# Expert weights: a 24th place, pairs chosen by rounds, and three of eight pairs loaded by GpSimd's queue

**Trace summary.** The page is one execution under the profiler, slowest core; times in us unless marked ns, Lnnn a source line. Parts: engine busy times, 40 slices in busy tenths (PEclk is TensorE's granted clock), DMA queues, the critical chain, the costliest instruction groups (busy, mean ns, idle before and its releaser), DMA issues.

```text
span 1588.2 us, 17742 instructions
## 1 busy us (share of the span) xinstructions
PE 1436.8 (90%) x7499; PEld 1017.2 (64%) x7499; DVE 582.2 (37%) x885; ACT 554.4 (35%) x713; POOL 672.7 (42%) x185
## 2 busy tenths in 40 slices
PE   8999999999999999999999999999986676666667
PEld 7877788877887778887788888978732121121112
DVE  4522423336352242333753877758510010010001
ACT  6356444333535644434345335474310000000001
POOL 6846587665784658786647674010000000000000
PEclk9999999999999999999999999989997788787778
DMA  8534457598553445659725444013989999999997
GB/s 294 186 115 151 159 170 232 182 321 288 185 185 117 148 159 171 230 202 342 278 90 179 144 147 147 1 67 135 420 360 429 428 429 428 428 428 428 428 428 298
DMA packets 114443, 395.37 MB, mean 249 GB/s; under 512 B 5543, under 2 KB 9444, under 8 KB 100412
## 3 DMA queue, kind: packets, MB, share of 16 engines
q1 hardware_dynamic: 112364, 388.70, 65.7%
q0 software_dynamic: 1456, 4.49, 0.8%
q10 hardware_dynamic: 544, 1.05, 0.2%
HBM read 393.16 MB, written 1.05 MB: 248 GB/s over the span
## 4 chain that ended last, share of the span: by engine, by line
PE 77%; DMA 19%; DVE 2%; ACT 1%; issue 1%; SPq 0%; DVEq 0%; ACTq 0%
PE psum L2253 18%; PE psum L2255 18%; PE psum L2254 18%; PE psum L1219 8%; DMA ring<-in_w_e_gate 6%; DMA ring<-in_w_e_down 6%; DMA ring<-in_w_e_up 6%; PE psum L1130 2%; PE psum L2406 1%; PE psum L1071 1%; PE psum L2433 1%; PE psum L2297 1%; PE psum L994 1%; PE psum L2482 1%; DMA hT<-in_w_e_up 1%; PE psum L1237 1%
## 5 line engine op out<-in xcount | busy, mean ns | idle before, releaser
L649 POOL TENSOR_TENSOR ring_lo<-ring,ring_hi 128x2048 fp32r<-128x2048 f32 x118 | 538.9, 4574 | 230.5 <-ACT ring_hi L629 230.4
L2255 PE MATMUL psum<-ring_hi,hT_hi 128*128 128x512 f32 (+2 forms) x912 | 352.6, 387 | 0.0
L2254 PE MATMUL psum<-ring_lo,hT_hi 128*128 128x512 f32 (+2 forms) x912 | 351.9, 386 | 0.0
L629 ACT ACTIVATE ring_hi<-ring 128x2048 fp32r<-128x2048 f32 (+1 forms) x127 | 239.9, 1889 | 318.8 <-DMA ring<-in_w_down 108.6
L2253 PE MATMUL psum<-ring_hi,hT_lo 128*128 128x512 f32 (+2 forms) x880 | 348.4, 396 | 0.4
L1219 PE MATMUL psum<-arena 128*32 128x512 f32 x792 | 238.4, 727 | 83.0 <-DMA arena<-in_w_e_gate 35.0
L1219 PE MATMUL psum<-ring,arena 128*32 128x512 f32 x720 | 202.0, 714 | 38.9 <-DMA ring<-in_w_e_down 11.7
L2255 PEld LDWEIGHTS psum<-ring_hi,hT_hi 128*128 128x128 f32 x912 | 171.2, 188 | 34.9
L2254 PEld LDWEIGHTS psum<-ring_lo,hT_hi 128*128 128x128 f32 x912 | 171.7, 188 | 31.0
L2253 PEld LDWEIGHTS psum<-ring_hi,hT_lo 128*128 128x128 f32 x880 | 165.4, 188 | 40.3 <-issue 6.6
L1219 PEld LDWEIGHTS psum<-arena 128*32 128x32 f32 x792 | 50.8, 129 | 188.5 <-issue 70.0
(11 more groups left out here) (457 smaller groups left out, 1806.0 us busy)
## 6 DMA issues: line engine op xcount, KB each, us to landing
ring<-in_w_in SPq DMA_DIRECT2D x59, 1024.0 KB, 5.2
ring<-in_w_up SPq DMA_DIRECT2D x32, 1024.0 KB, 5.6
ring<-in_w_down SPq DMA_DIRECT2D x32, 1024.0 KB, 5.5
arena<-in_w_e_up SPq DMA_DIRECT2D x15, 2048.0 KB, 24.6
ring<-in_w_e_down SPq DMA_DIRECT2D x15, 2048.0 KB, 17.5
arena<-in_w_e_down SPq DMA_DIRECT2D x13, 2048.0 KB, 22.0
ring<-in_w_e_gate SPq DMA_DIRECT2D x12, 2048.0 KB, 19.2
arena<-in_w_e_gate SPq DMA_DIRECT2D x12, 2048.0 KB, 25.0
```

The costliest lines, as they stand in the source:

```text
L629: act.activation(slot_hi(u)[:, 0:c, :], slot(u)[:, 0:c, :], ACT.Copy).then_inc(hi_sb, 1)
L649: eng.tensor_tensor(slot_lo(u)[:, 0:c, :], slot(u)[:, 0:c, :], slot_hi(u)[:, 0:c, :].bitcast(F32), ALU.subtract).then_inc(done, 1)
L2254: pe.matmul(dst, hi(k0 + k), w_lo, start=False, stop=False)
L2255: last = pe.matmul(dst, hi(k0 + k), w_hi, start=False, stop=stop and k == nk - 1)
```

**Timings so far.**

- time, median of 3: 1586.12 us
- the profiled execution's own time: 1590.06 us
- its span: 1588.2 us
- PE busy: 1436.8 us (90%)
- POOL busy: 672.7 us (42%)
- chain that ended last: PE 77%, DMA 19%, DVE 2%
- queue 1 (hardware_dynamic): 388.70 MB, 65.7% of 16 engines
- queue 0 (software_dynamic): 4.49 MB, 0.8%

**Task.**

```python
def ec_moe(x, w_router, w_e_gate, w_e_up, w_e_down):
    B, T, D = x.shape
    cap = CAP_FACTOR * T // N_EXPERTS
    aff = jax.nn.softmax((x @ w_router).astype(jnp.float32), axis=-1)
    g, idx = lax.top_k(aff.transpose(0, 2, 1), cap)
    xs = jax.vmap(lambda xb, ib: xb[ib])(x, idx)
    a = jnp.einsum('becd,edf->becf', xs, w_e_gate)
    u = jnp.einsum('becd,edf->becf', xs, w_e_up)
    y = jnp.einsum('becf,efd->becd', jax.nn.silu(a) * u, w_e_down) * g[..., None].astype(x.dtype)
    return jax.vmap(lambda yb, ib: jnp.zeros((T, D), x.dtype).at[ib.reshape(-1)].add(yb.reshape(-1, D)))(y, idx)
...
        h_l = modulate(rmsnorm(x, norm2[l]), sh2, sc2)
        x = x + g2[:, None, :] * ec_moe(h_l, w_router[l], w_e_gate[l], w_e_up[l], w_e_down[l])
```

**Change tried.**

- A 24th place, R + 15, made of three parts (1024, 512 and 512 columns): arena columns 0 to 1023, a table of consts, and a widened silu_c. Its unit comes in three transfers. The gate's row, which lay in the first part, is now built in group 0 in part of hT, from a column gate_col and matmuls with the identity.
- The order in which the first units are loaded (EX_ORDER) is set apart from the order in which they are used (EX_FIRST). The eight pairs lie on places whose units are used in the same or the next rounds. Every later load is a pair, up to unit 183.
- The first two of the later pairs are loaded as four halves of units each, EX_PARTS; the first halves wait for the second quarter of TensorE's first round.
- The pairs that go to ring places (4, 5), (2, 3) and (6, 7) are issued by GpSimd, in its software queue, each with the same wait for its place as before, and TensorE waits for them on semaphores of their own.
- Two fillers (keep_busy) are set otherwise, and the matmuls of the router's shift row are 128 columns wide instead of 16.

```diff
-EX_FIRST = [R + 14, R + 3, R, R + 2, R + 1, R + 4, R + 11, R + 6, R + 5, R + 7, 0, 4, R + 8, R + 9, 1, 5, R + 10, 2, 6, 3, 7, R + 12, R + 13]
+EX_FIRST = [R + 1, R + 2, R + 3, R + 4, R + 14, R + 6, R + 8, R + 5, R + 9, R + 10, 0, 1, R + 7, R, 4, 5, 2, 3, 6, 7, R + 11, R + 12, R + 13, R + 15]
+EX_ORDER = [EX_FIRST.index(s) for s in (R + 14, R + 3, R, R + 1, R + 2, R + 4, R + 15, R + 11, R + 5, R + 6, R + 7, 0, 4, R + 8, R + 9,
+                                        1, 5, R + 10, 2, 6, 3, 7, R + 12, R + 13)]
 NF = len(EX_FIRST)
-PAIRS = [(R + 2, R + 3), (R + 11, R + 6), (R + 8, R + 9), (0, 1), (4, 5), (R + 10, R + 1), (2, 3), (6, 7)]
+PAIRS = [(R + 1, R + 2), (R + 3, R + 4), (R + 6, R + 8), (R + 9, R + 10), (0, 1), (4, 5), (2, 3), (6, 7)]
...
+    late = [(8 * b + e, 8 * b + 4 + e) for b in range(NF // 8, 23) for e in range(EG)]
+    for n, (i, j) in enumerate(late + [(i, i + 1) for i in range(184, EX_UNITS, 2)]):
         place[i], place[j] = PAIRS[n % len(PAIRS)]
...
+        parted = [(0, 1024, arena[:, 0:1024]), (1024, 1536, consts[:, at["cos1"][0]:at["cos1"][0] + UN]), (1536, 2048, silu_wide[:, :])]
...
+        pool_in, pool_ahead = {4: mem_in, 2: blk_in, 6: b_in}, {4: 32, 2: 176, 6: 64}
+
+        def by_pool(load):
+
+            return len(load) == 2 and EX_PLACE[load[0]] in (4, 2, 6)
...
+                elif s == R + 15:
+                    sp.wait_ge(dec_v, 2 * MH)
+                    sp.wait_ge(gb_full, 1)
...
-            for i in range(NF):
+            for i in EX_ORDER:
                 u, src = U_EX + i, expert_unit(i)
                 first_free(EX_FIRST[i])
-                sp.dma_start(slot(u).rearrange("p c n -> p (c n)"), src).then_inc(landed(u), 16)
-            for load, held in EX_LATE:
+                if EX_FIRST[i] == R + 15:
+                    for a, b, part in parted:
+                        sp.dma_start(part, src[:, a:b]).then_inc(landed(u), 16)
+                else:
+                    sp.dma_start(slot(u).rearrange("p c n -> p (c n)"), src).then_inc(landed(u), 16)
+            sp.wait_ge(o2_half, 3)
+            for half in range(2):
+                for load, held in EX_LATE[:2]:
+                    if half:
+                        sp.wait_ge(slots_free, unit_done(U_EX + held))
+                    for i in load:
+                        u, cs = U_EX + i, slice(half * D, half * D + D)
+                        sp.dma_start(slot(u).rearrange("p c n -> p (c n)")[:, cs], expert_unit(i)[:, cs]).then_inc(landed(U_EX + load[0]), 16)
+            for load, held in EX_LATE[2:]:
                 u = U_EX + load[0]
+                if by_pool(load):
+                    continue
                 sp.wait_ge(slots_free, unit_done(U_EX + held))
                 if len(load) == 2:
                     sp.dma_start(pair_place(u), expert_pair(load[0])).then_inc(landed(u), 16)
...
+                if h == 0:
+                    pe.wait_ge(at_sb, 3)
+                    keep_busy(6, 4)
...
-            spread(2, 2)
-
-            keep_busy(6, 5)
+            keep_busy(6, 14)
...
+                        if g == 0 and part == 0 and q == 0 and (c, n) == (0, 1):
                             mm.then_inc(o2_half, 1)
...
+                if g == 0:
+                    for k in range(KC):
+                        last = pe.matmul(flat[1][:, k * P:(k + 1) * P], gate_col[:, k:k + 1].to_broadcast([P, P]), ident, start=True, stop=True)
+                    last.then_inc(gb_full, 1)
...
             pool.dma_start(last_row, w["final_norm_2"].partition_broadcast(P)).then_inc(rows_in, 16)
+            for load, held in EX_LATE:
+                if by_pool(load):
+                    u = U_EX + load[0]
+                    pool.wait_ge(slots_free, unit_done(U_EX + held))
+                    pool.dma_start(pair_place(u), expert_pair(load[0])).then_inc(pool_in[ring_slot(u)], 16)
```

More of the change, by code:

```diff
@@ L191 @@
 MORE_AT = (27648, 11264, 13312, 15360, 17408, 23552, 3072, 21504, 5120, 7168, 9216, 1024)
-ONCE = (R + 5, R + 7, R + 13, R + 14)
-EX_FIRST = [R + 14, R + 3, R, R + 2, R + 1, R + 4, R + 11, R + 6, R + 5, R + 7, 0, 4, R + 8, R + 9, 1, 5, R + 10, 2, 6, 3, 7, R + 12, R + 13]
+EX_FIRST = [R + 1, R + 2, R + 3, R + 4, R + 14, R + 6, R + 8, R + 5, R + 9, R + 10, 0, 1, R + 7, R, 4, 5, 2, 3, 6, 7, R + 11, R + 12, R + 13, R + 15]
+EX_ORDER = [EX_FIRST.index(s) for s in (R + 14, R + 3, R, R + 1, R + 2, R + 4, R + 15, R + 11, R + 5, R + 6, R + 7, 0, 4, R + 8, R + 9,
+                                        1, 5, R + 10, 2, 6, 3, 7, R + 12, R + 13)]
 NF = len(EX_FIRST)
-PAIRS = [(R + 2, R + 3), (R + 11, R + 6), (R + 8, R + 9), (0, 1), (4, 5), (R + 10, R + 1), (2, 3), (6, 7)]
+PAIRS = [(R + 1, R + 2), (R + 3, R + 4), (R + 6, R + 8), (R + 9, R + 10), (0, 1), (4, 5), (2, 3), (6, 7)]
 EX_WHOLE = 48 * (NE // EG) - EG
@@ L211, in expert_loads @@
     place = {i: s for i, s in enumerate(EX_FIRST)}
[L212 to L217, removed]
+    late = [(8 * b + e, 8 * b + 4 + e) for b in range(NF // 8, 23) for e in range(EG)]
+    for n, (i, j) in enumerate(late + [(i, i + 1) for i in range(184, EX_UNITS, 2)]):
         place[i], place[j] = PAIRS[n % len(PAIRS)]
     late += [(i,) for i in range(184, EX_UNITS)]
-    held, landings, loads, arrival = {s: i for i, s in enumerate(EX_FIRST)}, {}, [], {}
-    for load in [(i,) for i in range(NF)] + late:
+    by_queue = {}
+    held, landings, loads, arrival = {s: i for i, s in enumerate(EX_FIRST)}, {s: 1 for s in EX_FIRST}, [], {}
+    arrival.update({i: (s, 1) for i, s in enumerate(EX_FIRST)})
+    for n, load in enumerate(late):
         first = place[load[0]]
-        landings[first] = landings.get(first, 0) + 1
+        counts = by_queue if len(load) == 2 and first in (4, 2, 6) else landings
+        counts[first] = counts.get(first, 0) + (EX_PARTS if n < 2 else 1)
         for i in load:
[L225 to L228, removed]
+            arrival[i] = (first, counts[first])
+        loads.append((load, max(held[place[i]] for i in load)))
+        held.update({place[i]: i for i in load})
     return place, loads, arrival
+EX_PARTS = 4
 EX_PLACE, EX_LATE, EX_ARRIVAL = expert_loads()
@@ L262, in build @@
         col2 = {name: cols[:, 48 + a:48 + a + n] for name, a, n in ROWS2}
-        silu_c = sb("silu_c", [P, DEPTH, UC, 32])
+        silu_wide = sb("silu_c", [P, UN])
+        silu_c = silu_wide[:, 0:DEPTH * UC * 32].rearrange("p (l c n) -> p l c n", l=DEPTH, c=UC)
         stat = sb("stat", [P, 2, 4])
@@ L451, in build @@
         weighed = carve(25600, TT, NE * CAP)
-        g_row = carve(0, D)
+        g_row = hT_flat[:, D:2 * D]
         last_row = carve(26624, D)
@@ L465, in piece @@
             return v
-        modT = piece(700, 48, 2)
+        modT = piece(700, 16, 2)
+        gate_col = piece(732, KC)
         amp1 = piece(256, KC, 2)
@@ L487, in build @@
         row_in = sem("row_in")
-        more_in = [sem(f"more_in{i}") for i in range(NF - R - 2)] + [x_in, row_in]
+        more_in = [sem(f"more_in{i}") for i in range(NF - R - 3)] + [x_in, row_in, bias_in]
         h2_high = sem("h2_high")
@@ L607, in slot, with columns_of, expert_pair, pair_place @@
             return ring[:, s, :, :] if s < R else more_slots[s - R]
+        def columns_of(u, i):
+            if ring_slot(u) == R + 15:
+                a, _, part = parted[max(0, i - 1)]
+                return part[:, UN * i - a:UN * i - a + UN]
+            return slot(u).rearrange("p c n -> p (c n)")[:, UN * i:UN * i + UN]
+        pool_in, pool_ahead = {4: mem_in, 2: blk_in, 6: b_in}, {4: 32, 2: 176, 6: 64}
+        def by_pool(load):
+            return len(load) == 2 and EX_PLACE[load[0]] in (4, 2, 6)
+        def expert_pair(i):
+            name, h, e = ("w_e_gate_2", "w_e_up_2", "w_e_down_2")[i % 48 // 16], i // 8 % 2, EG * (i // 48) + i % EG
+            return w[name][0].rearrange("e (p h m) n -> e h p (m n)", p=P, h=2)[e, h]
+        def pair_place(u):
+            s = ring_slot(u)
+            if s < R:
+                return ring[:, s:s + 2, :, :].rearrange("p r c n -> p (r c n)")
+            return arena[:, MORE_AT[s - R]:MORE_AT[s - R] + 2 * UC * UN]
         def landed(u):
@@ L1075, in tensor_block2 @@
             pe.wait_ge(vt_a, 2)
-            pe.wait_ge(blk_in, 144)
+            pe.wait_ge(blk_in, 176)
             for k in range(KC):
-                last = pe.matmul(psum[:, 7, 4 * NE:5 * NE], shift2[:, k:k + 1].to_broadcast([P, P]), wr[:, k, 0:NE],
+                last = pe.matmul(psum[:, 7, 4 * NE:4 * NE + P], shift2[:, k:k + 1].to_broadcast([P, P]), small[:, 32 * k:32 * k + P],
                                  start=k == 0, stop=k == KC - 1)
@@ L1200, in tensor_block2 @@
             before_all = const("ones")[:, 0:1].to_broadcast([P, P])
-            pe.wait_ge(gb_sb, 2)
             pe.matmul(psum[:, 2, 0:NE], const("upto"), chosen[:, 0, :], start=True, stop=True)
@@ L1216, in experts @@
                                 unit_ready(u)
-                            rows = slot(u).rearrange("p c n -> p (c n)")
```

(30 more changed lines are left out.)

**Predicted.** The prediction took weight transfers to bound the kernel from about 1110 us. It took 2.4 + 2.7 = 5.1 us off, set 1.5 us for the second queue against it, and forecast 1582.0 us, range 1577 to 1594.

**After the run.** Slower: a run takes 1.5% more time than it did.

The changed kernel took 1610.51 us, the median of 4 runs (1605.66 to 1616.79), against 1587.62 us before (4 runs): a ratio of 1.0146, with a 95% interval of 1.0121 to 1.0172. It is 23 us slower. The span went from 1588.2 to 1608.7 us.

A forecast was written before the change was run, and what follows sets the result against it.

The forecast's parts named there:

- What bounds the stage: From about 1110 to 1574 us transfers bound the kernel at 422 to 428 GB/s; nothing in the expert stage is arithmetic-bound.
- The gain of the loads ahead: Around the start of the experts, a 24th place and earlier half loads take 2.4 + 2.7 = 5.1 us off.
- The first term: Between 1100 and 1110 us, the 24th place takes 1 MB of loads, leaving 2.4 us less behind the break.
- The second: Between 1150 and 1160 us, half loads released about 2.7 us earlier remove 2.7 us of a 5.5 us break.
- TensorE's chain hardly moves: Before 1110 us, TensorE's chain of work was to stay nearly unchanged; no size in us was given.
- the price of the second queue: In the expert stage, sharing engines with GpSimd's queue idles transfers 0 to 1 us in each of ten cycles, 1.5 in all.
- The strongest way to the other side: GpSimd's queue gets over half the bandwidth; TensorE's block lands 5 us later in each of ten cycles, time near 1620 us.

**Why the prediction was wrong.**

The prediction was 1582 us and the time was 1610.5, so the direction was missed: faster was forecast and slower was measured.

- **What bounds the stage** was right. The weights' transfers bounded the kernel from 1110 us on before, at 428 GB/s, and they bound it after with every pair on one queue. In the changed kernel TensorE's work of 8.2 to 13.5 us a cycle stands in the chain as well, in series with them, because nothing else is left to load.
- **The gain of the loads ahead** was right in kind. The sum was 5.1 us off: 2.4 us for the 24th place, and 2.7 us because the first late loads start earlier and shorten a break in the transfers at the start of the experts. With every pair on SyncE's queue the changed kernel took 1580.8 us against 1587.0 before, 6.3 us less. The first term was met: between 1100 and 1110 us the rate rose from 210 to 309 GB/s, which is 2.3 us at 428. The second was too small: between 1150 and 1160 us the rate rose from 192 to 371 GB/s, 4.2 us. The half loads came 3.1 us earlier against TensorE's first expert matmul (2.0 us behind it instead of 5.1), near the 2.7 of the prediction, and that matmul itself came 2.7 us earlier. With TensorE's fillers (keep_busy) and the shift row's matmuls put back as they were, on one queue, the gain was 3.1 us (interval 1.9 to 5.6). No run tries the two terms apart.
- **"TensorE's chain hardly moves"** was off. In the changed kernel it came to the experts 3.8 us earlier (1146.5 against 1150.3 us). The trace shows where: 2.1 us in the decay steps, where two products took 3.72 + 4.71 us instead of 6.25 + 5.39, and 1.7 us in the routing, where the granted clock was 1.00 instead of 0.81 and the first gather took 1.14 instead of 1.91 us. With one queue it came at 1147.6 us, and with one queue and the old fillers at 1148.1.
- **The step that failed** is the price of the second queue, put at 0 to 1 us of idle transfer time in each of ten cycles, 1.5 us in all. It was 29 us. Between GpSimd's issues of 1208.66 and 1551.26 us lie eight cycles of two blocks, 342.6 us. A cycle moves 16.8 MB, which at 428 GB/s is 39.2 us, so eight would be 313.6 us; 342.6 - 313.6 = 29.0 us without transfers, 3.6 us a cycle. With every pair on one queue the same kernel lost none of it: the rate was 428 GB/s, and it took 29.7 us less than the change.

The mechanism, which is the main cause of the outcome, is the split of the work between the queues. A block is the eight units, 8.4 MB, that TensorE uses in two rounds, loaded as four pairs. GpSimd's queue held three of the four pairs of every second block and SyncE's the rest. The engines gave each queue half (51.7% and 48.9% of their time over 28 us, 6.19 and 5.85 MB). So SyncE's block, which is used later, took half of the rate from GpSimd's block, which is used first. In the cycle that ends around 1335 us, GpSimd's three pairs took 34 us to let TensorE go on, and by then the next block was nearly complete as well. TensorE needed 8.6 us more before it freed a place, and neither queue had anything to load: 0 GB/s for about 3 us. On one queue the same blocks are issued some 20 us apart. A block then takes about as long, 31 us, from its issue to TensorE's use, but 11 us of these go to the block ahead of it, so one is always queued while TensorE works through the other. The page "DMA: Bandwidth & Descriptors" of the Trainium skill says in its section "SWDGE vs HWDGE vs iDMA" that an engine's software and hardware queues differ, and "the engine round-robins between them". The halves measured here, while both queues had transfers, agree.

The prediction had this mechanism, even halves included, and mis-sized two terms of it. It put the landing of the needed block at 29 us into the cycle, about what three pairs, 6.3 MB, take at half of 428 GB/s, and TensorE's work before it frees places at 9 us. That makes 38 us of a cycle of 39, so the streams would have run out just as the next loads began. Over the eight cycles the first took 33.0 us and the second 9.8 us on average, 42.8 us in all, 3.6 us more than the 39.2 us of transfers.

- The 4 us of the landing: SyncE issues its own pair of the same block 0.3 us ahead of GpSimd's three, and GpSimd's queue has a slow start. In the cycle from 1335 us it moved nothing up to 1339 us and 0.51 MB by 1342 us, where even halves from the start would have given it 1.4 MB. From 1342 to 1368 us it moved 5.77 MB, half of the rate as predicted. Why it starts late is not shown.
- The 0.8 us of TensorE's work: two of the eight cycles have the gather of the next group in a block (5.84 + 3.77 + 3.69 = 13.3 us in one), and those two are the longest of the eight, 45.1 and 46.7 us, where cycles without it took 38.8 to 44.0.

With no slack left, each such microsecond goes straight into the time. A sum that ended with places freed "only when the streams are nearly dry" had said that it stood on an edge; a range up to 1594 us did not follow from it. The sum has a small slip as well: 1586.1 - 5.1 + 1.5 is 1582.5, and 1582.0 was forecast. The strongest way to the other side was named as GpSimd getting more than half of the bandwidth, with both queues dry in each cycle and 1620 us. The dry queues came, but at half of the bandwidth.

The other explanations fell. It isn't mainly GpSimd's issuing as such: with two pairs of every block on each queue, GpSimd's queue carried more (88.4 instead of 67.4 MB), the rate was 428 GB/s in the steady part, and the kernel took 1586.5 us, 24 us less than the change. It isn't the new places or the pairing: they ran at 428 GB/s with one queue, and the old places and pairs with GpSimd's three pairs added took 1621.3 us, 34 us above the kernel before.

What stays open: the kernel with two pairs of every block on each queue took 5.7 us more than the one with a single queue, of which one gap between 1190 and 1195 us accounts for 3.1 us; with the old fillers the one-queue kernel took 3.2 us more, of which the traces show 0.9; and why TensorE's clock in the decay steps differed between kernels with the same work there isn't known.

**What to carry to other kernels.**

Where one queue already keeps the transfer engines at their rate, a second queue brought no bandwidth (430 against 428 GB/s here); it changed the order of arrival. Split loads so that every queue holds a share of each block in the order of use, never one block on one queue and the next on the other, or the later block halves the rate of the one that is waited for. And work out the slack of a ring first: time to load the blocks still queued, less the time in which the consumer frees a place; here one queue had 20 - 9 = 11 us of it, and the uneven split used up all and 3.6 us a cycle more.

**What the runs showed of the hardware.**

- Two queues, one of them GpSimd's software queue, shared the 16 engines almost evenly with 2 MB transfers on both (51.7% to 48.9%), and their sum was 430 GB/s, no more than the 428 GB/s of one queue alone.
- GpSimd issued a load of 2 MB in 0.53 us, and the software queue carried 88.4 MB in one kernel at the full joint rate of 428 GB/s in the steady part.
- GpSimd's queue started late beside SyncE's: after the issues of 1208.7, 1335.5, 1379.5 and 1468.8 us it moved nothing for over 3 us, and from 1335.5 to 1342 us 0.51 MB, against 1.75 MB on SyncE's queue.
- The same 16 matmuls of a decay step took 3.6 to 3.7 us at a granted clock of 1.00 and up to 6.25 us at a lower one (0.56 between 1060 and 1065 us). Three kernels with the same work and the same fillers there took 3.62, 4.71 and 5.30 us for the second product, so one execution of each doesn't tell what a short filler is worth.
